# A decoder block on eight cores: 16 modulation sums moved from the projection to the attention heads

### What is the reference?

```python
ada = silu(c) @ w_ada + b_ada                       # w_ada: 1024 x 6144
sh1, sc1, gt1, sh2, sc2, gt2 = split(ada, 6)
u = rmsnorm(h, g_mix) * (1 + sc1) + sh1
z = u @ w_in                                        # split into the inputs of both branches
hm = sigmoid(om) * norm(mlstm_chunkwise(...))       # 4 heads of 128
oa = mla_attention(...)                             # 8 heads, softmax over 1024 keys
y = sigmoid(gate_m) * (hm @ w_branch_m) + sigmoid(gate_a) * (oa @ w_branch_a)
h = h + gt1 * (y @ w_out)
u2 = rmsnorm(h, g_ffn) * (1 + sc2) + sh2
h = h + gt2 * ((silu(u2 @ w_g) * (u2 @ w_up)) @ w_ffn_out)
return rmsnorm(h, g_final)
```

### Which lines change?

The copies and sums of pairs 16 to 23 leave the projection. In `stage_mix` they are 16 single sums with two new buffers of 128 x 1024 (`late`): SyncE issues copy n when sum n-2 has ended, and from `num_done` on it alternates panel loads and copies. VectorE does one sum before the heads, and in head h sums 2h+1 and 2h+2, behind `turned(h)` and `maxima(h + 2)`. The gate columns `m.gcol` are now made at the end of the heads, and `csil` (silu of `c`) lives on to that stage. Pairs 13 to 15 are loaded and summed at other places of the projection.

```diff
-NADA, FIRST, ADA_SLOTS = 24, KT, 3
-ADA_BEFORE = {P_V + 1: (11,), P_V + 3: (12,), P_QM: (13, 14, 15), P_QM + 1: (16,), P_QM + 2: (17,), P_QM + 3: (18,),
-              P_QL: (19, 20), P_OM: (21, 22), P_OM + 1: (23,)}
+NADA, EARLY, FIRST, ADA_SLOTS = 24, 16, KT, 3
+LATE = 2 * (NADA - EARLY)
+ADA_BEFORE = {P_V + 1: (11,), P_V + 3: (12,), P_QM: (13,), P_QM + 1: (14,), P_QM + 2: (15,)}
...
-                if p in (P_G, P_G + 2):
-                    sp.wait_ge(ada_done, NADA - 2 + (p - P_G) // 2)
+                if p == P_G:
+                    sp.wait_ge(ada_done, EARLY)
...
@@ stage_mix, SyncE
-            for n in range(P_BM + RAW, P_BM + RAW + XRAW):
-                if n == P_BM + RAW:
-                    sp.wait_ge(num_done, 1)
-                load_panel(sp, m, n)
+            def late_load(n):
+                if n >= 2:
+                    sp.wait_ge(late_done, n - 1)
+                sp.dma_start(late[:, n % 2, :], io.w_ada[2 * EARLY + n]).then_inc(late_landed[n % 2], 16)
+            for n in range(LATE - XRAW + 2):
+                late_load(n)
+            sp.wait_ge(num_done, 1)
+            for i in range(XRAW):
+                load_panel(sp, m, P_BM + RAW + i)
+                if i < XRAW - 2:
+                    late_load(LATE - XRAW + 2 + i)
@@ stage_mix, VectorE
+            def late_sum(n):
+                dve.wait_ge(late_landed[n % 2], 16 * (n // 2 + 1))
+                w, b = late[:, n % 2, :], 2 * EARLY + n
+                dve.scalar_tensor_tensor(out=w, in0=w, scalar=1.0, in1=m.csil[:, :], op0=ALU.mult, op1=ALU.mult,
+                                         accum_out=m.ada[:, b:b + 1]).then_inc(late_done, 1)
             maxima(0)
             maxima(1)
+            late_sum(0)
             for h in range(AH):
...
                 turned(h)
                 if h + 2 < AH:
                     maxima(h + 2)
+                for n in range(2 * h + 1, min(2 * h + 3, LATE)):
+                    late_sum(n)
...
+            dve.wait_ge(late_done, LATE)
+            c = COLS["b_gt1"][0]
+            dve.tensor_tensor(m.gcol[:, :], m.ada[:, 2 * EARLY:2 * NADA], m.cols[:, c:c + 2 * KT], ALU.add)
             dve.wait_ge(e_ready, AH)
             step(dve.reciprocal(rr[:, :], rs[:, :]))
```

More of the change, by code:

```diff
@@ L232, in stage_project @@
         m.graw = ada_raw[:, :, :, :].rearrange("p a s k -> p (a s) k")
-        csil = alloc("csil", [P, D])
+        csil = m.csil
         aff, scale_bias = alloc("aff", [P, 2 * KT]), alloc("scale_bias", [P, KT])
@@ L507, in _ @@
             act.activation(m.gos[:, :], banks(m, 5), ACT.Sigmoid).then_inc(z_drained, 1)
-            act.wait_ge(ada_done, NADA)
+            act.wait_ge(ada_done, EARLY)
             for i in range(4):
@@ L620, in _ @@
             low(P_V + 2, 1)
-            ada_pair(dve, 15)
             low(P_V + 3, 1)
-            ada_pair(dve, 16)
             dve.wait_ge(lat_drained, NC)
@@ L630, in _ @@
             step(dve.tensor_tensor(m.ig[:, :, :], m.ig[:, :, :], bc(m.const[:, K_GMASK:K_GMASK + NC], MH), ALU.add))
-            ada_pair(dve, 17)
             low(P_QM, 2)
@@ L639, in _ @@
                 step(dve.tensor_tensor(m.tailsum[:, t, :], m.tailsum[:, t + 1, :], m.lf[:, t + 1, :], ALU.add))
-            ada_pair(dve, 18)
-            ada_pair(dve, 19)
             low(P_QM + 2, 1)
+            ada_pair(dve, 15)
             dve.wait_ge(lat_rms, 1)
@@ L656, in _ @@
             dve.tensor_tensor(m.kr[:, :, ROPE // 2:ROPE], rot[:, 2, :, :], rot[:, 3, :, :], ALU.add)
-            ada_pair(dve, 20)
-            ada_pair(dve, 21)
             low(P_QM + 3, 1)
-            ada_pair(dve, 22)
             low(P_QL, 2)
-            ada_pair(dve, 23)
             low(P_OM, 4)
@@ L686, in _ @@
             dve.tensor_tensor(m.gos[:, :], m.gos[:, :], m.rows[:, R_MH:R_MH + MW], ALU.mult)
-            dve.wait_ge(ada_done, NADA)
+            dve.wait_ge(ada_done, EARLY)
             dve.wait_ge(bias_ready, 1)
@@ L693, in _ @@
             dve.tensor_tensor(m.aff2[:, 0:KT], m.aff2[:, 0:KT], g_ffn, ALU.mult)
-            c = COLS["b_gt1"][0]
-            dve.tensor_tensor(m.gcol[:, :], m.ada[:, 4 * KT:6 * KT], m.cols[:, c:c + 2 * KT], ALU.add)
             m.dve_steps = own.n
@@ L834, in stage_mix @@
         num = alloc("num", [P, MH, VA])
+        late = alloc("late_ada", [P, 2, D])
+        late_landed, late_done = [sem(f"late_landed{i}") for i in range(2)], sem("late_done")
         ckvt_split, krt_split, qr_split, qabs_split, mask_ready = (sem(n) for n in ("ckvt_split", "krt_split", "qr_split", "qabs_split", "mask_ready"))
@@ L1573, in program @@
             m.sq, m.rows = tmp("sq", [P, 2, QR]), tmp("rows", [P, NROWS])
+            m.csil = tmp("csil", [P, D])
             m.wuq, m.wuv, up = tmp("wuq", [P, QR // P, AH * AQK]), tmp("wuv", [P, AH, AV]), tmp("wukt", [P, AH * P])
```

### What does the profiler show before the change?

How to read it: one execution, slowest core, us unless ns; L and a number is a source line. 1 busy time by engine, 2 the same in 40 slices (tenths; PEclk the granted TensorE clock), 3 DMA queues, 4 the chain that set the end, 5 groups by cost and what they waited for, 6 DMA issues and landing times. The chain is left out here.

```text
span 395.0 us, 5271 instructions; the slowest of 8 cores (390.7 to 395.0 us)
## 1 busy us (share of the span) xinstructions
PE 358.0 (91%) x1900; PEld 301.1 (76%) x1900; DVE 297.2 (75%) x422; ACT 252.2 (64%) x384; POOL 41.5 (11%) x56
## 2 busy tenths in 40 slices
PE   3749999899999997798979999989979999999993
PEld 1647788699999995477767798777837888888983
DVE  1796958999985998985855334359974999998985
ACT  3786756366742464979987733356675888787761
POOL 1510004930020000000022500100000000000000
PEclk9987999999999999999979999999989999999998
DMA  6999999976599869996000009479979999999951
GB/s 185 327 335 326 260 335 301 312 262 231 202 291 348 259 177 298 318 331 215 0 2 0 3 0 248 179 129 316 337 283 255 326 336 341 335 291 341 334 208 54
DMA packets 26654, 95.12 MB, mean 241 GB/s; under 512 B 2882, under 2 KB 3010, under 8 KB 26628
## 3 DMA queue, kind: packets, MB, share of 16 engines
q1 hardware_dynamic: 26194, 94.46, 74.4%
q10 hardware_dynamic: 434, 0.32, 0.3%
HBM read 94.25 MB, written 0.52 MB: 240 GB/s over the span
## 5 line engine op out<-in xcount | busy, mean ns | idle before, releaser
L190 ACT ACTIVATE whi<-raw 128x1024 fp32r<-128x1024 f32 (+2 forms) x56 | 57.7, 1037 | 40.1 <-PE ps L214 19.0
L197 DVE TENSOR_TENSOR wlo<-raw,whi 128x1024 fp32r<-128x1024 f32 (+2 forms) x57 | 67.5, 1202 | 12.5 <-ACT whi L190 12.1
L197 DVE TENSOR_TENSOR wlo<-xraw,whi 128x1024 fp32r<-128x1024 f32 x50 | 60.5, 1222 | 6.8 <-ACT whi L190 6.0
L212 PE MATMUL ps<-whi,upair 128*128 128x296 f32 (+3 forms) x176 | 59.6, 339 | 6.1 <-DVE wlo L197 4.7
L190 ACT ACTIVATE whi<-xraw 128x1024 fp32r<-128x1024 f32 x50 | 52.5, 1060 | 14.4 <-PE ps L214 12.9
L213 PE MATMUL ps<-wlo,upair 128*128 128x296 f32 (+3 forms) x176 | 58.9, 335 | 0.0
L214 PE MATMUL ps<-whi,upair 128*128 128x296 f32 (+3 forms) x176 | 58.8, 334 | 0.0
L212 PEld LDWEIGHTS ps<-whi,upair 128*128 128x128 f32 x176 | 33.1, 188 | 11.2 <-DVE wlo L197 5.7
L285 DVE SCALAR_TENSOR_TENSOR ada_raw<-ada_raw,csil 128x1024 f32<-128x1024 f32 x32 | 39.0, 1254 | 1.4 <-DMA ada_raw<-in_w_ada 1.3
L214 PEld LDWEIGHTS ps<-whi,upair 128*128 128x128 f32 x176 | 33.0, 188 | 1.8
L213 PEld LDWEIGHTS ps<-wlo,upair 128*128 128x128 f32 x176 | 33.2, 188 | 1.4
(11 more groups left out here) (279 smaller groups left out, 728.3 us busy)
## 6 DMA issues: line engine op xcount, KB each, us to landing
xraw<-in_panels SPq DMA_DIRECT2D x54, 512.0 KB, 10.7
raw<-in_panels SPq DMA_DIRECT2D x50, 512.0 KB, 9.1
ada_raw<-in_w_ada SPq DMA_DIRECT2D x15, 1024.0 KB, 11.1
gsig<-in_w_ada SPq DMA_DIRECT2D x8, 1024.0 KB, 10.1
arena<-in_x SPq DMA_DIRECT2D x8, 512.0 KB, 11.0
ada_raw<-in_panels SPq DMA_DIRECT2D x8, 512.0 KB, 10.3
raw<-in_panels SPq DMA_DIRECT2D x4, 384.0 KB, 14.3
raw<-in_panels SPq DMA_DIRECT2D x3, 444.0 KB, 15.1
```

Source lines behind the costliest of these rows:

```text
L190: act.activation(m.whi[:, rank(n) % SLOTS, 0:width(n)], raw(m, n), ACT.Copy).then_inc(m.w_hi, 1)
L197: dve.tensor_tensor(m.wlo[:, rank(n) % SLOTS, 0:width(n)], raw(m, n), m.whi[:, rank(n) % SLOTS, 0:width(n)], ALU.subtract).then_inc(m.w_lo, 1)
L212: pe.matmul(out, lhs[0], rhs[0], start=start, stop=False)
```

### What were the times without the change?

| | |
|---|---|
| time, median of 3 | 396.36 us (396.3 to 396.48) |
| profiled execution | 396.78 us, span of its slowest core 395.0 us |
| busy, share of the span | PE 91%, VectorE (DVE) 75%, ScalarE (ACT) 64%, GpSimd (POOL) 11% |
| DMA | 95.12 MB, mean 241 GB/s |

### Did it help?

The edit cost 3.7% of the run time.

| | before | after |
|---|---|---|
| time, median | 396.25 us | 411.06 us |
| ratio, 95% interval | | 1.0373 (1.034 to 1.0407) |
| spans of the eight cores in the profiled execution | 390.7 to 395.0 us | 400.2 to 409.9 us |
| granted TensorE clock, mean of a core | 0.972 to 0.980 | 0.958 to 0.971 |

A forecast was written before the change was run, and what follows sets the result against it. The prediction took TensorE to bound the projection and tail, and the two-buffer chain of landings and sums on in-order VectorE to bound the heads' end. -4.4 + 10.5 = about +6 us gave 402.8 us, range 399.5 to 406.5.

The forecast's parts named there:

- The projection wins 4.4 us: Second half of the projection: moving eight sums and 8 MB of copies away removes TensorE's waits for low halves, 4.4 us gained.
- Three turns of 4.8 + 1.2 us, from sum 9 to sum 15, each a landing and a sum in the same buffer: Attention heads: sums 11, 13 and 15 follow sum 9 in one buffer, each 4.8 + 1.2 us, ending at 264.3 us.
- The landing time of 4.8 us: Attention heads: estimated time for one 512 KB copy alone to land; with 5.7 us the total would be +9 us.
- Then 3.8 us to the end of the heads: After sum 15: gate columns, reciprocals, mLSTM norm and last product take 3.8 us, ending near 268 us instead of 257.6 us.
- -4.4 and +10.5: Whole kernel: 4.4 us gained in the projection, heads ending 10.5 us later; together about +6 us.
- sum 9 came 0.3 us later than forecast: Attention heads: sum 9 starts no earlier than head 6's maximum at 243.6 us; with 1.5 us of waits ends near 246.3 us.
- If the landings are hidden, VectorE's own work and the gain cancel, 395.5 us: Heads, strongest opposing case: only VectorE's 8.5 us of sums against some 5 us of gaps remain, cancelled by the projection's gain.
- the tail gives nothing back: Tail after the heads: it is limited by TensorE, waits for the late heads, and recovers none of the 10.5 us.

### Why the direction was right and the size wrong

**The main cause of the 14.8 us** is that VectorE, which takes its instructions in order, waited for the moved copies of `w_ada` to land, with the attention's own work behind each wait. Two things made it wait: a ring of two buffers, and the issue of copies 10 to 15 behind the wait for the numerators, between eight panel loads of 512 KB. With all copies and sums kept, but six buffers and the copies ahead of the panels, the kernel took 401.1 us, 1.0104 of the kernel before in place of 1.0373: 2.7%, or 10.7 us, of the loss is gone. Six buffers alone left 1.0257.

**The account**, as ratios to the kernel before, times 396 us. Leaving out all moved work gave 0.9962: the projection wins 1.5 us. The sums alone, with no copies, gave 1.008: VectorE's own work costs 4.7 us. All copies with next to no waits gave 1.0104: 1.0 us more, which is not clear of the noise (the intervals overlap). The waits are the rest, 10.7 us, up to 1.0373. Together 14.8 us (the terms are rounded).

**"The projection wins 4.4 us": over-sized three times.** The prediction took all 4.7 us that TensorE waited there for low halves of weight panels, and booked them as the fault of the sums that move. They are seven waits, and on the slowest core the last of these sums ended at 148.6 us. Only the first wait, 0.94 us at 149.8 us, stood behind moved sums. Of the six later ones, one stood behind the landing of a panel, and five, 2.9 us together, behind rows of a convolution that VectorE computes there before and after the change. Without the sums the first wait is gone on all eight cores, and 2.8 to 4.0 us of the others are left. The row named the right engine, but not which of its work held the low halves up. (TensorE also had a wait of 1.0 us at 184.4 us in the stretch that the prediction read, at the start of the next stage.)

**"Three turns of 4.8 + 1.2 us, from sum 9 to sum 15, each a landing and a sum in the same buffer": the right mechanism, under-sized.** On the slowest core sum 9 ended at 243.6 us and sum 15 at 265.4 us, 7.3 us per turn and not 6.0: 3.8 us in all. The landing time of 4.8 us was that of a copy alone in the queues, and the panel loads that the change puts between the copies had no term. With two buffers and all copies ahead of the panels a turn took 5.1 to 5.9 us over the cores, with the panels in between 6.4 to 7.5 us. The landing time was also taken as one number for all cores. It was 3.3 / 4.0 / 7.4 us (least, median, most) on the fastest core and 3.9 / 5.8 / 9.5 us on the slowest; the metric is the slowest, and the spread of the cores' spans went from 4.3 to 9.7 us. The Trainium skill, page "DMA: Bandwidth & Descriptors", section "Anatomy of one DMA", puts one copy at about 2.0 us fixed and its bytes at 436 GB/s, which for 512 KB is an estimate of 3.2 us. That section is on copies issued by GpSimd; the shortest landing on each core here, of copies issued by SyncE, took 3.2 to 4.0 us, at or above it, and the longest on each core 7.3 to 9.5 us.

**"Then 3.8 us to the end of the heads": a term was left out.** The last latent product (probabilities times the latent rows) stood behind VectorE's late copy of turned probabilities. TensorE had waited 6.7 us and then 4.7 us, its granted clock was 0.50 (1.2 GHz), and the product took 6.57 us, not 3.69 us. So the heads ended 2.8 us later than the chain of sums alone gives, and the gate rows right behind took 3.22 us, not 1.95 us. With idle matmuls in those waits the product took 3.6 to 3.7 us on seven of eight cores, and the tail began 2.5 us earlier, though some of that is shorter landings in the one execution measured. The Trainium skill, page "TensorE: Matmul & The Clock Gate", section "What's actually happening", says that the gated clock is the default and that activity lifts it; this trace agrees, with 1.00 in 248 to 252 us, 0.54 in the 4 us without a matmul behind it, and 0.50 until TensorE had worked again.

**The steps against the forecast**, on the slowest cores of the two profiled executions: the end of the heads was forecast 6.1 us later (-4.4 and +10.5) and came 14.4 us later, at 272.0 us and not 257.6 us. The projection ended 3.0 us earlier and not 4.4 us, which makes 1.4 us; sum 9 came 0.3 us later than forecast from there; the three turns make 3.8 us and the end of the heads 2.8 us. (The forecast's own terms give 402.5 us; it named 402.8 us.)

**"If the landings are hidden, VectorE's own work and the gain cancel, 395.5 us": wrong too.** With the sums alone the kernel was slower by 0.8%, and with the landings hidden by 1.0%, so the change loses even without its waits. The gain was 1.5 us, and the sums of heads 5 and 6 delay the copies of turned probabilities directly. In both kernels the last latent product took 5.4 us on seven of eight cores, 1.7 us more than before, which that step had no term for.

**What was right:** that the kernel gets slower, and that the two-buffer ring's chain of landings reaches past the heads. That the tail gives nothing back held on the slowest core: from its first transpose to the end it took 137.0 us before and 137.6 us after. On the other seven cores it took 135.3 to 135.9 us after the change, and the median of the eight was 137.1 us before, so those cores did get some 1.7 us back; why was not tried.

**Not settled:** how the landing waits split between the ring and the panels in the full time. Six buffers alone, and two buffers with the copies ahead of the panels, were each worth about 5 us at the start of the tail. But of the second there are only two times (407.5 and 408.2 us), and its tail was longer, by 3.8 us in the median of the cores; on the slowest core TensorE waited 5.7 us there for one step, 1.9 us in the changed kernel. How much of the waits' 10.7 us is TensorE's clock is not settled either. Why landings are longer on some cores than on others was not tried.

### What carries over to other kernels?

Idle time of an engine is not room for work that waits: what an in-order engine waits for is paid by everything behind it, so price moved work by its buffers' turnaround (landing + use, here 6.4 to 7.5 us a turn) and by what else is in the queue at that moment, on the worst core. An issue that stands behind an unrelated wait of the queue's engine loses the idle time of the queues: with six buffers SyncE stood 13 us at that wait, and then six copies and eight panels came at once. And before a wait is booked as a gain, take it apart in the timeline: of 4.7 us that TensorE waited for VectorE, 0.9 us stood behind the work that was taken away.

### What did the runs show of the hardware?

Copies of the same 512 KB landed in 3.2 us at the least and 9.5 us at the most within one stage of one execution of the changed kernel, over its eight cores, and the median differed between cores that run the same program, 3.9 to 5.8 us. The waits this makes on an in-order engine reach TensorE's clock: on the slowest core it fell during a stop of 6.7 us and stayed at 1.2 GHz (0.50) from 253 to 269 us, through a short stretch of work, a second stop of 4.7 us and most of the product behind it.
